# Head 0 from x times scale, with norm and shift applied to its outputs, and a mixer cycle in another order

**Profile.** How to read it: one execution, slowest core, us unless ns; L and a number is a source line. 1 busy time by engine, 2 the same in 40 slices (tenths; PEclk the granted TensorE clock), 3 DMA queues, 4 the chain that set the end, 5 groups by cost and what they waited for, 6 DMA issues and landing times.

```text
span 748.8 us, 12339 instructions; the slowest of 8 cores (739.7 to 748.8 us)
## 1 busy us (share of the span) xinstructions
PE 629.1 (84%) x4160; PEld 352.8 (47%) x4160; DVE 285.3 (38%) x484; ACT 255.0 (34%) x416; POOL 97.3 (13%) x186
## 2 busy tenths in 40 slices
PE   0247699779587576899999769999999999999995
PEld 0123456446364343445555345555555555444474
DVE  1362726339267262544344553121122122113243
ACT  1246744665566324122222656211111211112111
POOL 2002203504525142000000000000000000000000
PEclk9758899999899877889999979999999999999997
DMA  8994945613509843287353032566665322000212
GB/s 195 223 197 117 163 75 93 109 34 57 128 13 159 184 137 135 42 219 191 55 101 57 2 57 56 96 105 110 107 108 104 58 39 39 1 0 15 99 71 99
DMA packets 18076, 72.03 MB, mean 96 GB/s; under 512 B 2400, under 2 KB 7648, under 8 KB 13024
## 3 DMA queue, kind: packets, MB, share of 16 engines
q0 software_dynamic: 7440, 44.70, 34.9%
q1 hardware_dynamic: 10576, 26.55, 10.9%
HBM read 108.07 MB, written 7.86 MB: 155 GB/s over the span
## 4 chain that ended last, share of the span: by engine, by line
PE 73%; DMA 9%; issue 6%; ACT 5%; DVE 5%; POOL 2%; SPq 0%; DVEq 0%; ACTq 0%; POOLq 0%
PE ps L457 43%; PE ps L663 13%; PE ps L639 5%; DMA xT<-x 5%; PE ps L648 4%; DMA pstr<-poolM 3%; PE ps L614 2%; DMA first<-w_ada 1%; PE ps L492 1%; ACT hT L719 1%; PE ps L471 1%; PE ps L506 1%; DVE ntmp L914 1%; POOL Xb L1130 1%; PE ps L516 1%
## 5 line engine op out<-in xcount | busy, mean ns | idle before, releaser
L457 PE MATMUL ps<-hT,ring 128*128 128x512 bf16 (+1 forms) x1824 | 350.8, 353 | 20.0 <-DVE modT L868 8.2
L457 PEld LDWEIGHTS ps<-hT,ring 128*128 128x128 bf16 x1824 | 180.8, 100 | 177.3 <-issue 38.5
L1050 DVE TENSOR_TENSOR actT<-ps,silt 128x512 bf16<-128x512 f32 (+1 forms) x66 | 39.6, 602 | 146.8 <-PE ps L457 138.6
L842 ACT ACTIVATE silt<-ps 128x512 f32<-128x512 f32 (+1 forms) x66 | 34.6, 526 | 143.3 <-PE ps L457 142.8
L663 PE MATMUL ps<-actT,fow 128*128 128x512 bf16 (+1 forms) x396 | 72.6, 345 | 0.0
L1043 DVE SCALAR_TENSOR_TENSOR xT<-ps,modT,xT 128x512 f32<-128x512 f32 (+1 forms) x48 | 31.3, 660 | 96.2 <-PE ps L663 74.4
L696 ACT ACTIVATE sqb<-xT 128x512 bf16<-128x512 f32 (+1 forms) x48 | 25.9, 555 | 109.0 <-DVE xT L1043 78.3
L663 PEld LDWEIGHTS ps<-actT,fow 128*128 128x128 bf16 x396 | 38.9, 98 | 33.1
L1121 POOL TENSOR_SCALAR sbf<-Xb,eout,ein 128x128 bf16<-128x128 f32 x64 | 29.7, 476 | 103.4 <-DVE Xb L993 71.7
L648 PE MATMUL ps<-mergedT,ring 128*128 128x512 bf16 (+1 forms) x192 | 38.6, 363 | 0.1
L483 PE MATMUL ps<-sqx,onesb 128*128 128x512 bf16 (+1 forms) x24 | 8.3, 507 | 34.1 <-DVE sqx L885 32.7
(11 more groups left out here) (125 smaller groups left out, 664.7 us busy)
## 6 DMA issues: line engine op xcount, KB each, us to landing
first<-w_ada POOLq DMA_DIRECT2D x12, 1024.0 KB, 10.9
ring<-wffin POOLq DMA_DIRECT2D x11, 1024.0 KB, 10.5
xT<-x SPq DMA_DIRECT2D x8, 1024.0 KB, 14.3
ring<-w_mrg POOLq DMA_DIRECT2D x8, 768.0 KB, 11.2
fow<-wffout POOLq DMA_DIRECT2D x6, 704.0 KB, 13.7
y<-xT SPq DMA_DIRECT2D x8, 512.0 KB, 3.2
ring<-w_head POOLq DMA_DIRECT2D x4, 768.0 KB, 14.8
invb<-invc SPq DMA_DIRECT2D x4, 640.0 KB, 5.4
```

Of the source, the lines that this page charges most:

```text
L457: ins = pe.matmul(pt[:, 0:n], w[:, kc, :], hT[:, kc, t0:t0 + n], start=kc == 0, stop=kc == KC - 1)
L842: act.activation(silt[:, N[it] % 2, 0:n], ps_of(it, 0)[:, 0:n], AF.Silu, bias=0.0, scale=1.0).then_inc(a_ff, 1)
L1050: dve.tensor_tensor(actT[:, j, t0:t0 + n], ps_of(it, 1)[:, 0:n], silt[:, N[it] % 2, 0:n], ALU.mult).then_inc(v_act, 1)
```

**Old kernel.**

| of the profiled execution | before |
|---|---|
| its time, us | 750.34 |
| span of the slowest core, us | 748.8 |
| TensorE busy, us (share) | 629.1 (84%) |
| VectorE / ScalarE / GpSimd busy, us | 285.3 / 255.0 / 97.3 |
| TensorE busy in 0 to 25, 25 to 50, 50 to 75, 75 to 100 us | 3.67, 7.05, 17.45, 18.86 |
| TensorE busy in 125 to 150, 150 to 175, 175 to 200 us | 20.57, 19.73, 17.10 |
| granted clock in 25 to 50 / 50 to 75 / 75 to 100 / 125 to 150 us | 0.57 / 0.77 / 0.84 / 0.93 |
| share of the DMA engines in 0 to 25 / 25 to 50 us | 0.92 / 1.01 |

**Task.**

```python
h = rmsnorm(x, norm1_g) * (1.0 + scale1) + shift1      # shift1, scale1 from silu(c) @ w_ada
zq, zf_fwd, zf_bwd, zi, zog, zpool, zga, zgb = jnp.split(h @ w_in, SPLITS, axis=-1)
f = lb + (1.0 - lb) * sigmoid(zf)                      # per direction, 4 heads of 128 columns
S_t = f_t * S_(t-1) + k_t v_t^T;  o_t = S_t^T q_t      # k_t = 1 - f_t, forward and backward
o = rmsnorm(o_fwd + o_bwd) * norm_g * silu(zog)
x = x + gate1 * ((sigmoid(zga) * (o @ w_branch_a) + sigmoid(zgb) * (pool(zpool) @ w_branch_b)) @ w_out)
x = x + gate2 * (swiglu(rmsnorm(x, norm2_g) * (1.0 + scale2) + shift2));  y = rmsnorm(x, final_g)
```

**Change tried.** For head 0 alone, hT first takes x times the scale column ("gm"), with no norm and no shift; the gate and query products run on it, VectorE multiplies their outputs by the row norm on the way out of PSUM ("rm"), and the shift's part, a small product of the shift with head 0's weights ("hb"), is added as the bias of the sigmoid and of a copy ("ev"). hT is then filled as before by "xn" and "mod" for all other products. The weight blocks load in the order conditioning 2, 3, head 0, conditioning 0, 1, values, and the output gate weights go to a freed slot. In the cycle, output gate and pooling products, the state and output steps ("end", "po") and the first gate piece of heads 2 and 3 stand at other places, the sigmoids of that piece ("se") follow the norm step, GpSimd's small sums run with "gs", and weight loads with "ge" or "end". PSUM banks are dealt out in other sets at the start.

```diff
-    order += [("rms", 0, 0), ("xn", 0), ("ada", 0), ("ada", 1), ("rms", 0, 1), ("xn", 1), ("ada", 2), ("ada", 3)]
-    order += [("mod", 0, 0), ("mod", 0, 1), ("pf", 0, 0), ("pq", 0, 0), ("rms", 0, 2), ("xn", 2), ("mod", 0, 2)]
-    order += [("pf", 0, 1), ("pq", 0, 1), ("pf", 0, 2), ("gl", 0), ("pq", 0, 2)]
+    order += [("ada", 2), ("ada", 3), ("rms", 0, 0), ("gm", 0), ("rs", 0), ("xn", 0), ("pf", 0, 0), ("pq", 0, 0), ("rm", 0)]
+    order += [("rms", 0, 1), ("gm", 1), ("rs", 1), ("pf", 0, 1), ("ada", 0), ("pq", 0, 1), ("rms", 0, 2), ("gm", 2), ("rs", 2)]
+    order += [("rm", 1), ("ada", 1), ("hb",), ("pf", 0, 2), ("pq", 0, 2), ("ev", 0), ("mod", 0, 0), ("rm", 2), ("ev", 1)]
+    order += [("gl", 0), ("xn", 1), ("mod", 0, 1)]
     v = [[("v", hh, q) for q in range(3)] for hh in range(4)]
-    order += v[0] + [("gs", 0, 0), ("gs", 0, 1), ("ge", 0, 0), ("ge", 0, 1), ("zog", 0), ("ada", 4), ("zog", 1), ("pf", 1, 0)]
+    order += v[0][0:2] + [("gs", 0, 0), ("xn", 2), ("mod", 0, 2), ("gs", 0, 1), v[0][2], ("ge", 0, 0), ("ge", 0, 1), ("zog", 0), ("ada", 4), ("zog", 1), ("pf", 1, 0)]
     zp = [("zp", i) for i in range(NT)]
     p1 = [[("p1", g, tg) for tg in range(3)] for g in range(4)]
     p2 = [[("p2", g, tg) for tg in range(3)] for g in range(4)]
...
         order += [("u", hh, 1, 0), ("u", hh, 1, 1), ("st", hh, 1)] + on[1] + [("pq", nx, 2), v[nx][1]]
-        order += [("zog", 2), ("zog", 3)] if hh == 0 else []
         order += [("gs", nx, 1), ("ge", nx, 0), v[nx][2], ("u", hh, 2, 0), ("u", hh, 2, 1), ("st", hh, 2)] + on[2]
-        order += zp[3 * hh:3 * hh + 2] + [("ge", nx, 1), ("ada", 6 + 2 * hh), zp[3 * hh + 2]]
+        order += [[], zp[0:2], zp[5:7]][hh] + [("ge", nx, 1), ("ada", 6 + 2 * hh)]
+        order += [[("zog", 2), ("zog", 3)], zp[2:4], zp[7:9]][hh] + [("end", hh)] + [("po", hh, tg) for tg in range(3)]
         order += [("pf", nx + 1, 0)] if hh < 2 else [zp[9]]
-        order += [("end", hh)] + [("po", hh, tg) for tg in range(3)] + [("nm", hh, tg) for tg in range(3)]
+        order += ([zp[4]] if hh == 1 else []) + [("nm", hh, tg) for tg in range(3)] + ([("se", nx + 1)] if hh < 2 else [])
     order += [("mg", 0, 0), ("tr", 3, 0, 0), ("tr", 3, 0, 1), ("mg", 0, 1)] + [("sc", 3, tg, 0) for tg in range(3)]
     order += [("tr", 3, 1, 0), ("tr", 3, 1, 1), ("mg", 0, 2), ("on", 2, 0), ("sc", 3, 0, 1), ("sc", 3, 1, 1)] + p1[0]
     order += [("sc", 3, 2, 1), ("u", 3, 0, 0), ("u", 3, 0, 1), ("st", 3, 0), ("on", 2, 1), ("ada", 11)] + p2[0] + p1[1]
...
-PSUM_OF = {"ada": 1, "rms": 1, "rb": 1, "v": 1, "zp": 1, "zog": 3, "pf": 2, "pq": 1, "tr": 1, "sc": 1, "u": 1, "po": 1,
+PSUM_OF = {"hb": 1, "ada": 1, "rms": 1, "rb": 1, "v": 1, "zp": 1, "zog": 3, "pf": 2, "pq": 1, "tr": 1, "sc": 1, "u": 1, "po": 1,
            "nm": 1, "p1": 1, "p2": 1, "mg": 2, "mb": 2, "wo": 1, "ff": 2, "fo": 1}
 POOL_OF = {"v": "z", "zog": "z", "rb": "r", "wo": "l", "ff": "l", "fo": "l", "u": "u", "pf": "g", "pq": "g", "tr": "u", "sc": "u", "po": "o", "nm": "u", "zp": "g", "p1": "g", "p2": "g"}
 PSUM_POOL = lambda it: "g" if (it[0] == "ada" and it[1] >= 4) or (it[0] == "mg" and it[1] < 2) or (
-    it[0] == "v" and it[1] > 0) else POOL_OF.get(it[0], "all")
-BANKS = {"z": (5, 6, 7, 2, 3, 4), "u": (0, 1), "g": (2, 3, 4), "o": (5, 6, 7), "all": tuple(range(8)), "l": tuple(range(7)), "r": (7,)}
+    it[0] == "v" and it[1] > 0) else "s" if it[0] in ("rms", "hb", "ada") else "f" if it[0] in ("pf", "pq") and it[1] == 0 else POOL_OF.get(it[0], "all")
+BANKS = {"s": (6, 7), "f": (0, 1, 2, 3, 4, 5), "z": (5, 6, 7, 2, 3, 4), "u": (0, 1), "g": (2, 3, 4), "o": (5, 6, 7), "all": tuple(range(8)), "l": tuple(range(7)), "r": (7,)}
...
+            if kind in ("pf", "pq") and it[1] == 0:
+                return v_rm, 3 * it[2] + (sub + 1 if kind == "pf" else 3)
...
-        for b in range(4):
-            add_block(("ada", b), w_ada_d[b], 10 + b)
+        for b, slot in ((2, 10), (3, 13), (0, 11), (1, 12)):
+            add_block(("ada", b), w_ada_d[b], slot)
...
-        add_block("zog", w_zog_d, 2)
+        add_block("zog", w_zog_d, 10)
...
-        LOAD_AFTER = {it: NEXT_IN[k] for k, it in ends.items() if k in NEXT_IN}
+        LOAD_AFTER = {}
+        for k, it in ends.items():
+            if k in NEXT_IN:
+                if it[0] in ("ada", "pq", "zp") and ORDER.index(("tr", 0, 0, 0)) < ORDER.index(it) < ORDER.index(("mg", 0, 0)):
+                    it = next(q for q in ORDER[ORDER.index(it):] if q[0] in ("ge", "end"))
+                LOAD_AFTER.setdefault(it, []).append(NEXT_IN[k])
...
+                    ins.then_inc(t_full, 1)
+                elif kind == "hb":
+                    pt = bank_for(it, 0)
+                    pe.wait_ge(v_sh, 1)
+                    for j in range(3):
+                        w = wtile(k, j * KC * 128, (KC, 128))
+                        for kc in range(KC):
+                            ins = pe.matmul(pt[:, 2 * j:2 * j + 2], w[:, kc, :], shT[:, kc, :], start=kc == 0,
+                                            stop=kc == KC - 1)
                     ins.then_inc(t_full, 1)
...
-                        pe.wait_ge(a_h, ACT_KC * (tg + 1))
-                        pe.wait_ge(v_h, DVE_KC * (tg + 1))
+                        pe.wait_ge(a_g, G_ACT * (tg + 1))
+                        pe.wait_ge(v_g, (KC - G_ACT) * (tg + 1))
...
-                if kind in ("rms", "rb"):
-                    _, layer, tg = it
-                    t0, n, g = TGS[tg]
-                    rn = N[it] if kind == "rms" else 3 + N[it]
-                    act.wait_ge(t_full, full(it, 0))
-                    act.activation(rstd[:, t0:t0 + n], ps_of(it, 0)[:, 0:n], AF.Ln, bias=EPS,
+                if kind == "gm":
+                    tg = it[1]
+                    t0, n, g = TGS[tg]
+                    act.wait_ge(v_G, 2)
+                    for kc in range(G_ACT):
+                        act.activation(hT[:, kc, t0:t0 + n], xT[tg][:, kc, :], AF.Copy, bias=0.0,
+                                       scale=G1[:, kc, g:g + 1]).then_inc(a_g, 1)
+                if kind in ("rs", "rb"):
+                    tg = it[-1]
+                    t0, n, g = TGS[tg]
+                    rn = tg + 1 if kind == "rs" else 3 + N[it]
+                    of = ("rms", 0, tg) if kind == "rs" else it
+                    act.wait_ge(t_full, full(of, 0))
+                    act.activation(rstd[:, t0:t0 + n], ps_of(of, 0)[:, 0:n], AF.Ln, bias=EPS,
                                    scale=1.0 / D).then_inc(a_rs, 1)
                     act.wait_ge(a_rs, 2 * rn - 1)
                     act.activation(rstd[:, t0:t0 + n], rstd[:, t0:t0 + n], AF.Exp, bias=0.0, scale=-0.5).then_inc(a_rs, 1)
...
-                        act.wait_ge(v_G, 2)
+                        act.wait_ge(v_mod, 4)
                         act.wait_ge(v_xn, 2 * (tg + 1))
+                        act.wait_ge(t_full, full(("pq", 0, tg), 0))
...
-                elif kind == "pf":
-                    _, hh, tg = it
-                    t0, n, g = TGS[tg]
+                elif kind == "ev":
+                    g = it[1]
+                    c = slice(1024 * g, 1024 + 256 * g)
+                    act.wait_ge(v_rm, 6 + 3 * g)
+                    act.wait_ge(v_hb, 1)
                     for dr in range(2):
-                        if hh >= 1:
-                            act.wait_ge(a_lf, 2 * (hh - 1) + dr + 1)
-                            act.wait_ge(v_kd, 2 * (hh - 1) + dr + 1)
-                        act.wait_ge(t_full, full(it, dr))
-                        act.activation(SGt[:, dr, t0:t0 + n], ps_of(it, dr)[:, 0:n], AF.Sigmoid, bias=0.0,
+                        act.activation(SGt[:, dr, c], SGt[:, dr, c], AF.Sigmoid, bias=hb[:, 1 + dr, g:g + 1],
+                                       scale=1.0).then_inc(a_sg, 2 - g)
+                    act.activation(q32[:, c], q32[:, c], AF.Identity, bias=hb[:, 0, g:g + 1], scale=1.0).then_inc(a_q, 2 - g)
+                elif (kind == "pf" and it[1] > 0 and (it[1] < 2 or it[2] > 0)) or kind == "se":
+                    hh = it[1]
+                    tg = it[2] if kind == "pf" else 0
+                    t0, n, g = TGS[tg]
+                    for dr in range(2):
+                        act.wait_ge(a_lf, 2 * (hh - 1) + dr + 1)
+                        act.wait_ge(v_kd, 2 * (hh - 1) + dr + 1)
+                        act.wait_ge(t_full, full(("pf", hh, tg), dr))
+                        act.activation(SGt[:, dr, t0:t0 + n], ps_of(("pf", hh, tg), dr)[:, 0:n], AF.Sigmoid, bias=0.0,
                                        scale=1.0).then_inc(a_sg, 1)
...
-                elif kind == "pq":
+                elif kind == "pq" and it[1] > 0:
                     _, hh, tg = it
                     t0, n, g = TGS[tg]
-                    if hh >= 1:
-                        act.wait_ge(v_qq, 2 * hh)
+                    act.wait_ge(v_qq, 2 * hh)
                     act.wait_ge(t_full, full(it, 0))
```

(55 more changed lines are left out.)

**Estimate beforehand.** Over about the first 250 us, where the change acts, waits and no full engine were taken to set the time. 750.6 - 4.5 (start) - 9 (three head cycles) = 737 us, range 725 to 750 us.

**After the run.** Run time went up by 4.4%.

The kernel became slower: 782.97 us median (782.53 to 783.78, 4 runs) against 750.68 us, ratio 1.0438 [1.0423, 1.0453], so 32 us more.

A forecast was written before the change was run, and what follows sets the result against it.

The forecast's parts named there:

- The forecast gain of 3 us in each of three head cycles: First three head cycles: two gaps in TensorE's work partly closed, 3 us kept per cycle, 9 us in all.
- Both gaps that the gain was drawn from: TensorE, each head cycle: 7.2 us behind late evictions, 137.96 to 145.19 us; 3.5 us before next head's transposes, 151.18 to 154.63.
- The sums go ahead of the state work: GpSimd in the head cycles: sums that hold up ScalarE's exponentials run earlier, to shorten the 7.2 us gap.
- Filler products have left the first gap: TensorE in the 7.2 us gap: fewer products fill it, so less is gained; 3 us kept per cycle.
- head 0's first product: Kernel start: with raw x times scale, TensorE starts head 0 near 35 us instead of 52.8 us.
- The gain of 4.5 us at the end of the scan preparation: Head 0's scan preparation, and the conditioning product at 91.06 us, come 4 to 5 us earlier; 4.5 in the sum.
- The load of pooling weights after the third cycle: After the third head cycle: this load stays and merely starts earlier; from 300 us on nothing changes.
- The strongest way to slower: Norm and shift between head 0's scans make VectorE end last, outputs wait for states: 756 us; slower by over 0.5% 0.10.

**Why the prediction was wrong.**

The prediction was 737 us and a gain; the kernel took 783 us. The main cause of the outcome is the loads within the head cycles: the change issues a freed weight slot's next load not when the slot is free but at the next "ge" or "end" step of GpSimd. With that one rule taken out of the changed kernel, the slowest of cores 4 to 7 took 740.5 us instead of 781.4 (742.34 us in the fastest execution, all cores, instead of 782.97); with that one rule put into the kernel before, it took 764.8 us instead of 747.5. The new order of steps turns a loss of 17 us into one of 41.

- The forecast gain of 3 us in each of three head cycles, 9 us in all, is the step that failed. The rule stood in the diff and got no term: the prediction followed where the products go, and not when the weights of each product are issued. Measured, the cycles became 11.9, 8.3 and 22.0 us longer. TensorE waited 21.15, 11.62 and 18.76 us for conditioning blocks that GpSimd issued 5.67, 2.46 and 3.14 us after TensorE stood ready for them.
- The 9 us are not there without the rule either. In the two traced executions (medians of the eight cores), the kernel without the rule had a first cycle 4.0 us and a second 1.4 us shorter than the kernel before, and a third 4.1 us longer; the three together took 140.5 against 142.0 us. A part of this is work moved: of the ten pooling input products, which were dealt 3, 3 and 4 to the cycles, the first cycle now has none and the others five each.
- Both gaps that the gain was drawn from were misread. The first was taken as 7.2 us, from the end of the conditioning product at 137.96 us to 145.19, but that is a stretch of the chain of waits: TensorE had 16 more products in it, and waited 3.76 us. The second was to be filled by gate products; these now stand ahead of the norm's row sums, and TensorE waits behind those as before, 2.11 and 0.94 us in the first cycle. TensorE's timeline before:

```profile
137.81 1.89 PE L516 MATMUL ps<-ring,hT 128*128 128x512 bf16 x8
139.54 1.89 PE L457 MATMUL ps<-hT,ring 128*128 128x512 bf16 x8
145.19 3.22 PE L457 MATMUL ps<-hT,ring 128*128 128x512 bf16 x8 [3.76 <-DVE modT L868]
...
153.43 0.27 PE L593 MATMUL ps<-sqb,onesb 128*128 128x256 bf16 x1 [2.02 <-ACT rstd L810]
154.63 1.36 PE L541 MATMUL ps<-identb,kT 128*128 128x128 bf16 x10 [0.94 <-ACT rstd L810]
```

and after:

```profile
161.66 3.62 PE L469 MATMUL ps<-hT,ring 128*128 128x512 bf16 x16
165.11 0.59 PE L614 MATMUL ps<-sqb,onesb 128*128 128x512 bf16 x2
167.82 0.27 PE L614 MATMUL ps<-sqb,onesb 128*128 128x256 bf16 x1 [2.11 <-ACT rstd L848]
169.03 0.61 PE L562 MATMUL ps<-identb,kT 128*128 128x128 bf16 x8 [0.94 <-ACT rstd L848]
```

- "The sums go ahead of the state work" was counted as gain only. Moved there, the backward direction's sum waits for VectorE's scan, and the deferred loads stand behind it: with the sums alone put back, the late loads kept, the kernel took 772.15 us.
- "Filler products have left the first gap" was seen, but only as something that lessens the gain. With a late block that gap is the wait itself: with the products ahead of the waiting one again, the late loads kept, the kernel took 767.51 us.
- The block's place in the queue was not looked at. A 768 KB block goes out ahead of it in two cycles; with the order of the two turned round the kernel took 774.34 us.
- The start: head 0's first product was forecast near 35 us and came at 35.56 us, 17.25 us earlier than before. The gain of 4.5 us at the end of the scan preparation was wrong in size: the backward scan ended at 84.82 us instead of 85.67, since norm and scaling of the last tokens, 76.53 to 80.73 us, stand between the two scans. The conditioning product after the first output gate came 2.7 us later, 93.72 us, as its block waits for the last scaling pass and went out at 81.34 us, not 69.84. The new start alone, put into the kernel before, was worth about 1 us (746.5 against 747.5 us on the slowest of cores 4 to 7).
- The load of pooling weights after the third cycle was to stay and merely start earlier. TensorE's two waits for it, 6.35 and 4.23 us before, became 2.88 us in all after, as the products came later; without the rule they were 3.26 and 4.51 us.
- The strongest way to slower was named as VectorE ending last and outputs waiting for states, 756 us. Neither happened: the backward scan ended earlier, and without the rule no output product of the three cycles waited longer than 0.65 us on the traced slowest core.
- Without the rule, the forecast would still have missed half of its 13.5 us: about 7 us were gained on the slowest of cores 4 to 7 (740.5 against 747.5), and the whole kernel's ratio to before, 0.996 [0.9889, 1.0032], is not clear of 1. By the medians of the traces 1.5 us lie in the three cycles and some 2 us in the shorter wait for pooling weights. The rest stands behind the first merge product, where in 305 to 350 us the granted clock was 1.00 on all cores without the rule and 0.90 to 1.00 in the kernel before; that the clock is all of this rest was not shown.

**What to carry to other kernels.**

Where an order of steps is changed, write for each weight block three times beside each other: when its slot is free, when the issuing engine reaches the issue, when the first product wants it. An engine that issues loads and also computes makes its waits the waits of every load behind them; put the load ahead of such a step, the block that is wanted first ahead in the queue, and independent products ahead of the one that may wait.

**What the runs showed of the hardware.**

From issue to landing, a conditioning block of 1,024 KB took 8.3 to 8.8 us with no other weight block in the queue, 10.5 to 10.7 us with 768 KB blocks behind it, and 13.8 to 15.3 us with a 768 KB block ahead. The Trainium skill, "DMA: Bandwidth & Descriptors", section "Anatomy of one DMA", gives for one DMA 2.0 us plus the bytes over 436 GB/s. For these loads, which read 32 bits for each 16 they write, that makes an estimate of 4.4 us by the 1,024 KB written and of 6.8 us by the 2,048 KB read; with all eight cores loading they took longer than either, and the measurement decides.

A wait can cost more than its length. Windows of 25 us after the change (TensorE's busy time is the second column of numbers, PEclk the granted clock):

```profile
100.00:125.00 25.00, 23.03 (x265) 16.29 (x264) 12.23 (x28) 13.00 (x19) 4.36 (x11) 1.00 0.37 62
125.00:150.00 25.00, 3.68 (x50) 2.14 (x48) 11.62 (x16) 6.19 (x10) 14.68 (x24) 0.60 0.58 100
```

The second window is mostly the 21.15 us wait. After it the granted clock was 0.50, the level of 1.2 GHz, in 150 to 153 us and 0.95 in 153 to 160 us, and the 48 output gate products took 11.49 us. The kernel before, coming from busy stretches, ran the same products from 122.92 us on at a granted clock of 1.00, the level of 2.4 GHz, in 8.81 us: 2.7 us more on top of the wait.
